# A hybrid decoder layer on eight cores: parts of two feed-forwards begin beside the projections of blocks 0 and 7

### What does this kernel compute?

```python
# x: (8, 4096, 1024) float32, one layer; D_FF = 2816
h = rms_norm(x, ffn1_norm_g[l])
x = x + 0.5 * swiglu(h, ffn1_w_gate[l], ffn1_w_up[l], ffn1_w_down[l])
h = rms_norm(x, mix_norm_g[l])
proj = h @ w_in[l]
z_a, q, k_c, v_c, k_s, v_s, k_w, v_w, g = jnp.split(proj, SPLIT_OFFSETS, axis=-1)
y_a = gmlp_mixer(jax.nn.gelu(z_a), ...)       # causal spatial gating in chunks of 128
y_b = nsa_mixer(q, k_c, v_c, k_s, v_s, k_w, v_w, g, ...)   # compressed, selected and window attention
x = x + jnp.concatenate([y_a, y_b], axis=-1) @ w_out[l]
h = rms_norm(x, ffn2_norm_g[l])
x = x + 0.5 * swiglu(h, ffn2_w_gate[l], ffn2_w_up[l], ffn2_w_down[l])
x = rms_norm(x, final_norm_g[l])
```

### What does the change do?

The plan alone changes. For block -1 (ahead of block 0), the first 72 groups (9 gate and up pairs) of feed-forward 2 are merged with the projections of block 0, and the rest with attention 0. For block 6, the first 56 groups (7 pairs) of feed-forward 13 are merged with the projections of block 7; the last 22 groups (down columns 6 and 7) are held back from attention 7. Column 6 goes between block 7's output projection and the matmuls that sum the squares of its norm, column 7 between the reciprocal root of that norm and its eight scaling steps.

```diff
+def flat(groups):
+    return [s for _, steps in groups for s in steps]
+
-def between(b):
+def between(b, rest=()):
...
     if b == 7:
-        return L + norm_steps(n3)[8:]
+
+        a = len(rest) - 11
+        return L + flat(rest[:a]) + norm_steps(n3)[8:11] + flat(rest[a:]) + norm_steps(n3)[11:]
...
-    L += merged(A, [], 1)
+    L += flat(A)
+    ahead = None
     for b in range(-1, NBLK):
         if b >= 0:
-            n = FFN_IN_X[b]
-            A = ffn_groups(n, pre=4 * b - 1 if 1 <= b <= 6 else None, post=4 * b + 5 if b < 7 else None)
+            A = ahead or ffn_groups(FFN_IN_X[b], pre=4 * b - 1 if b >= 1 else None, post=4 * b + 5)
+            ahead = None
+            if b == 7:
+
+                A, rest = A[:-22], A[-22:]
+                A[-1][1].append(rest[1][1].pop())
             L += merged(A, attention_groups(b), 0.95)
-        L += between(b)
-        if b < 7:
-            A = ffn_groups(FFN_IN_Z[b], mid=4 * b + 8) if b in FFN_IN_Z else []
+        L += between(b, rest if b == 7 else ())
+        if b in (-1, 6):
+            A = ffn_groups(FFN_IN_X[b + 1], post=5 if b < 0 else None)
+            begun = (9 if b < 0 else 7) * 8
+            A, ahead = A[:begun], A[begun:]
             L += merged(A, proj_groups(b + 1), 0.9)
-    L += merged(ffn_groups(15, pre=27, post=31), [], 1)
+        elif b < 6:
+            L += merged(ffn_groups(FFN_IN_Z[b], mid=4 * b + 8), proj_groups(b + 1), 0.9)
+    L += flat(ffn_groups(15, pre=27, post=31))
```

### What does the profiler show before the change?

The page is one execution under the profiler, slowest core; times in us unless marked ns, Lnnn a source line. Parts: engine busy times, 40 slices in busy tenths (PEclk is TensorE's granted clock), DMA queues, the critical chain, the costliest instruction groups (busy, mean ns, idle before and its releaser), DMA issues.

```text
span 3403.1 us, 60977 instructions; the slowest of 8 cores (3383.0 to 3403.1 us)
## 1 busy us (share of the span) xinstructions
PE 3137.2 (92%) x20188; PEld 1506.2 (44%) x20188; DVE 1288.3 (38%) x2845; ACT 1598.9 (47%) x2819; POOL 162.0 (5%) x308
## 2 busy tenths in 40 slices
PE   5677997799999999999999999999999999999998
PEld 2223443344444444445444454444544445445543
DVE  3233542154434434344434424244242442433232
ACT  2123342244524554266524664257742577577731
POOL 2121001100000100000000100001000000000000
PEclk9988999899999999999999999999999999999999
DMA  9998378954464444534364434633245322422244
GB/s 190 212 201 189 113 183 165 210 147 146 119 170 132 134 130 134 155 92 125 117 170 125 117 89 136 172 89 122 81 134 171 86 91 73 139 72 67 68 133 133
DMA packets 247766, 453.54 MB, mean 133 GB/s; under 512 B 32395, under 2 KB 55179, under 8 KB 246188
## 3 DMA queue, kind: packets, MB, share of 16 engines
q1 hardware_dynamic: 208620, 372.14, 38.0%
q0 software_dynamic: 35136, 74.30, 11.8%
q10 hardware_dynamic: 3712, 3.21, 0.4%
HBM read 434.10 MB, written 62.44 MB: 146 GB/s over the span
## 4 chain that ended last, share of the span: by engine, by line
PE 77%; DMA 9%; ACT 5%; issue 4%; DVE 3%; SPq 2%; ACTq 0%; DVEq 0%; POOL 0%; POOLq 0%
PE psb L725 16%; PE psb L702 16%; PE psb L712 15%; PE psb L859 10%; PE psb L885 5%; PE psb L861 4%; PE psb L911 3%; PE psb L739 3%; PE psb L799 2%; ACT PT L1075 2%; DMA W<-scr_w 1%; DMA W<-w 1%; DMA W<-wg 1%; DMA W<-wd 1%; PE psb L691 1%
## 5 line engine op out<-in xcount | busy, mean ns | idle before, releaser
L1075 ACT ACTIVATE PT<-psb 128x512 bf16<-128x512 f32 x1452 | 847.1, 597 | 386.1 <-PE psb L859 192.7
L712 PE MATMUL psb<-hF,W 128*128 128x512 bf16 x2816 | 767.5, 383 | 21.8 <-DMA W<-wu 17.7
L702 PE MATMUL psb<-hF,W 128*128 128x512 bf16 x2816 | 766.4, 384 | 19.2 <-DVE hF L1138 12.1
L725 PE MATMUL psb<-actT,W 128*128 128x512 bf16 x2816 | 720.0, 382 | 17.9 <-DMA W<-wd 17.8
L985 ACT ACTIVATE th<-psb 128x512 f32<-128x512 f32 x352 | 210.2, 597 | 621.0 <-PE psb L702 616.7
L1144 DVE SCALAR_TENSOR_TENSOR th<-th,psb 128x512 f32<-128x512 f32 x352 | 241.3, 686 | 613.2 <-ACT th L985 612.7
L859 PE MATMUL psb<-QS,KS 128*128 128x512 bf16 x1056 | 401.2, 380 | 40.2 <-ACT PT L1075 38.9
L702 PEld LDWEIGHTS psb<-hF,W 128*128 128x128 bf16 x2816 | 257.2, 99 | 285.6 <-issue 51.0
L885 PEld LDWEIGHTS psb<-Vs,PT 128*128 128x128 bf16 x4224 | 268.0, 98 | 245.8 <-issue 10.4
L712 PEld LDWEIGHTS psb<-hF,W 128*128 128x128 bf16 x2816 | 252.0, 98 | 271.6 <-issue 48.7
L725 PEld LDWEIGHTS psb<-actT,W 128*128 128x128 bf16 x2816 | 252.1, 98 | 267.4 <-issue 40.8
(11 more groups left out here) (158 smaller groups left out, 2476.9 us busy)
## 6 DMA issues: line engine op xcount, KB each, us to landing
W<-scr_wg SPq DMA_DIRECT2D x308, 256.0 KB, 2.9
W<-scr_wu SPq DMA_DIRECT2D x308, 256.0 KB, 2.9
W<-scr_wd SPq DMA_DIRECT2D x224, 256.0 KB, 2.7
W<-scr_w SPq DMA_DIRECT2D x224, 128.0 KB, 3.9
W<-scr_wd SPq DMA_DIRECT2D x112, 192.0 KB, 2.4
W<-scr_wfm SPq DMA_DIRECT2D x84, 256.0 KB, 3.5
outT<-xb POOLq DMA_DIRECT2D x64, 256.0 KB, 3.1
W<-scr_wo SPq DMA_DIRECT2D x56, 256.0 KB, 2.8
```

The lines of the kernel that those rows point to most:

```text
L702: mm = pe.matmul(psb[bank_of["gate", n, f]][:, :], lhsT=wt[:, k, :], rhs=hF[:, k, :], start=k == 0, stop=k == 7)
L712: mm = pe.matmul(psb[bank_of["up", n, f]][:, :], lhsT=wt[:, k, :], rhs=hF[:, k, :], start=k == 0, stop=k == 7)
L725: mm = pe.matmul(psb[bank_of["dn", n, d]][:, :], lhsT=wt[:, f - 8 * s, :], rhs=actT[:, f, :], start=f == 0, stop=f == NF - 1)
L1075: act.activation(out=PT[t % 4][:, :], in_=psb[bank_of["sc", t]][:, :], func=AF.Exp, scale=0.125).then_inc(*S["ex"].up(t))
```

### What were the times without the change?

| What | Value |
|---|---|
| median of 3 runs (lowest, highest) | 3410.28 us (3409.43, 3558.34) |
| profiled execution: time, span of slowest core | 3404.67 us, 3403.1 us |
| PE busy | 3137.2 us (92%) |
| ACT busy | 1598.9 us (47%) |
| DVE busy | 1288.3 us (38%) |
| HBM read, written | 434.10 MB, 62.44 MB |
| chain that ended last | PE 77%, DMA 9%, ACT 5%, issue 4% |

### What did the forecast say?

The prediction took TensorE as the bound in most of the span, and DMA at block 0's projections. Gains of 8 (block 0), 5 (block 7) and 2 us (last norm) made 15 us less: 3395 us, range 3376 to 3410 us.

### Faster or slower?

Run time stayed within half a per cent, up by 0.33%.

The changed kernel takes 3417.01 us (median of 13 runs) against 3410.28 us (13 runs of before beside it); the ratio is 1.0033 with a 95% interval of 1.0019 to 1.0046, so it is about 11 us (6 to 16) slower. I had predicted 15 us less.

The account below looks back on a forecast made before the run.

Parts of the forecast that it names:

- Block 7's feed-forward: Around block 7: 112 matmuls (24 us) fill the projections, 44 (9.5 us) go to the last norm; 5 us net won.
- the price of what leaves attention 7: In attention 7: with 34 us less of matmuls, ScalarE comes near its limit, so part comes back as waits.
- The idle stretches of block 7's projections: Block 7's projections: clock partly 0.74, 5 us without a matmul in 20 us; 112 moved matmuls (24 us) fill it.
- The last norm: Output projection's end to first gate's end, 11.0 us, 3.5 of them work: moved matmuls fill most, 2 us won.
- Block 0: Block 0's projections, bound by DMA: 31 us of matmuls leave attention 0, the stage grows some 23 us, 8 us won.
- the growth of the projections' stage: Block 0's projections: 4.7 MB of weights and 2.1 MB of x take 23 to 34 us, partly prefetched; growth some 23 us.
- The strongest way to slower: Weight loads queue behind stores of cast weights, stalling early gates, and ScalarE binds attention 7: 15 us more, 3425 us.

### Why was the prediction wrong?

**Block 7's feed-forward (predicted: 5 us won by filling the projections, after ScalarE takes part back; measured with the norm: 6.9 us lost). This is the main cause.** The failed step is the price of what leaves attention 7: I knew that ScalarE comes near its limit there, but took it for a correction to a gain. It already limited the tiles that had no feed-forward matmuls beside them. A pair of them is 0.431 us of TensorE's own work, but in attention 7 a tile with a pair starts 0.769 us before the next and one without 0.450 us, so taking a pair out frees 0.32 us. With the exponentials of that block cut to half their width, the bare tiles went to 0.338 us (TensorE's own work) and the stretch from block 6's to block 7's output projection from 329.6 to 312.3 us. 156 matmuls, 78 pairs or 33.6 us, were moved out, and the attention became only 24.6 us shorter (261.5 to 236.9 us from its first score to the output projection): 9.0 us lost, against 78 x 0.11 = 8.6 us at the medians (which hold for 63 of the 78 pairs, those beside tiles without bias tables). The price is an average: with the last 44 matmuls put back alone, the attention grew by only 4.4 us, 0.20 us for a pair. The part around block 7 alone, without the part at block 0, is as slow as the whole change: ratio 1.0032 (1.0010 to 1.0053) beside 1.0033 (1.0019 to 1.0046).

**The idle stretches of block 7's projections (predicted: filled).** They were filled in part. In the 20 us looked at, TensorE has no stretch without matmuls and the full clock, where before 5 us were empty at a clock of 0.74; over the whole stage its idle time fell from 7.4 to 4.7 us (slowest core of each kernel). But from block 6's output projection to the first score of block 7, 69.8 us became 92.7 us (medians of 8 cores) for 24.1 us of matmuls, so only 1.2 us were won. Gates between the compression matmuls cost 0.23 us for each piece of eight, some 3.2 us over the 14 pieces more than before, which the prediction did not have; without that price 4.4 us would have been won. The Trainium skill's page "TensorEngine Tiling (Array Packing)", section "Tiling Modes", says that changing the tiling mode drains TensorE; the compression uses 64 rows of the array and the gates 128, and the trace agrees: weight loads of the compression come 0.42 us after the last load of a gate, those of a gate 0.17 us after the compression's.

**The last norm (predicted: 2 us won).** The mechanism was right and the size smaller: the tail (from block 7's output projection to the end) grew by 8.5 us for 9.5 us of matmuls moved into it, so 1.0 us was won. In the timeline after, of TensorE and then of VectorE, the normed input (L1153) is written only after the last moved matmul has ended and been drained (L1180), and the gates then follow at VectorE's pace:

```profile
3270.42 4.91 PE L740 MATMUL psb<-actT,W 128*128 128x512 bf16 x22
3276.94 0.38 PE L717 MATMUL psb<-hF,W 128*128 128x512 bf16 x1 [1.60 <-DVE hF L1153]
3277.60 4.56 PE L717 MATMUL psb<-hF,W 128*128 128x512 bf16 x7 [0.28 <-DVE hF L1153]
...
3275.44 0.69 DVE L1180 SCALAR_TENSOR_TENSOR xb<-psb,xb 128x512 f32<-128x512 f32 x1 [7.00 <-PE psb L740]
3276.05 5.38 DVE L1153 SCALAR_TENSOR_TENSOR hF<-xb,g_ffn_norm_g,rstd 128x512 bf16<-128x512 f32 x8
```

The three stages together, 9.0 - 1.2 - 1.0 = 6.8 us, are the 6.9 us measured around block 7.

**Block 0 (predicted: 8 us won, as the DMA stays full while 31 us of matmuls move under it; measured: some 2 us lost).** The failed term is the growth of the projections' stage, put at 23 us: that is 6.8 MB at 300 GB/s, the quick end of my own 23 to 34 us, chosen because part was to be prefetched, while the rows that I named had 203 and 258 GB/s. Attention 0 gave back all that was taken from it (161.2 to 128.3 us, means of 8 cores, 32.9 us for 31), but the projections grew from 85.6 to 120.8 us, by 35.2 us. I had spread the 2.1 MB of x over the stage as bytes. What counts is the order: they stand in the queue directly ahead of a gate weight that TensorE wants at once, so on the slowest core that weight lands 18 us after its issue, and TensorE stands still for 8.8 to 13.9 us on seven of eight cores, while in 270 to 280 us the DMA share of the slowest core was 0.77. With x queued ten gate loads later and nothing else changed, the stretch from the first projection to the output projection took 242.6 us against 249.1 us (246.9 before), and the projections grew by 28.5 us. So a gain was there, some 4 us of the 8, and these eight loads hid it. The other 4 us are the rest of the growth, 28.5 us where I had 23, less the 1.5 us that attention 0 gave back on top of the 31.

**The strongest way to slower** that I named had both mechanisms in kind, waits at early gates and an attention 7 bound by ScalarE, with 3425 us. I gave them too little weight. They came in another form, too: the gates wait behind x, not behind the stores at nearly every weight, and ScalarE binds single tiles long before it is busy all the time.

### What carries over to other kernels?

A matmul moved between stages is worth its duration only where TensorE is the limit at every step; look at the spacing of single tiles with and without filler, since a stage with TensorE busy at 95% and ScalarE at 79% had tiles that waited for ScalarE. Before work is pulled ahead, read the issue order of the queue that feeds it: a bulk load that was harmless behind a deep prefetch becomes a stall when the work after it is wanted at once. Matmuls that use another part of the array are better left in long pieces: each cut cost 0.23 us here.

### What did the runs show of the hardware that was not expected?

Back-to-back exponentials of 128x512 start 0.48 to 0.50 us apart though each takes 0.597 us; a half-width one takes 0.38 us. Eight compression matmuls on 64 rows took 0.46 us in a long piece and 0.69 us when cut out between matmuls on 128 rows, so the round there and back cost 0.23 us. A 256 KB load that took 2.9 us in the median took 18 us behind 2.1 MB of other loads of the same queue, with other transfers beside them.
